# The last doubling of a triangular block inverse, made on one 64x64 quarter instead of the whole 128x128 tile

**Profile.** The page is one execution under the profiler, slowest core; times in us unless marked ns, Lnnn a source line. Parts: engine busy times, 40 slices in busy tenths (PEclk is TensorE's granted clock), DMA queues, the critical chain, the costliest instruction groups (busy, mean ns, idle before and its releaser), DMA issues. The chain is left out here.

```text
span 1065.2 us, 16930 instructions; the slowest of 8 cores (1057.4 to 1065.2 us)
## 1 busy us (share of the span) xinstructions
PE 922.6 (87%) x6744; PEld 836.8 (79%) x6744; DVE 613.1 (58%) x1288; ACT 404.9 (38%) x753; POOL 275.6 (26%) x151
## 2 busy tenths in 40 slices
PE   5999999955778778699999999988997699999995
PEld 4999999854345344689988888977997589999995
DVE  6634666553562776667777776427365466666213
ACT  4424444432227341133323322226444445444441
POOL 4311332131100100011000000003554336555662
PEclk9999999975868889699999999988998889999998
DMA  6414333417000001111111110303544245555651
GB/s 156 127 60 116 133 119 105 139 41 201 13 28 27 15 0 28 41 40 29 30 28 29 27 29 16 122 1 120 175 143 137 62 138 196 177 181 173 193 169 40
DMA packets 59822, 95.96 MB, mean 90 GB/s; under 512 B 26784, under 2 KB 37344, under 8 KB 59616
## 3 DMA queue, kind: packets, MB, share of 16 engines
q1 hardware_dynamic: 59584, 94.36, 29.0%
q0 software_dynamic: 160, 0.52, 0.2%
HBM read 82.02 MB, written 12.85 MB: 89 GB/s over the span
## 5 line engine op out<-in xcount | busy, mean ns | idle before, releaser
L1840 POOL TENSOR_TENSOR fi_wlo<-spare,fi_whi 128x1024 fp32r<-128x1024 f32 x66 | 161.8, 2468 | 190.6 <-ACT fi_whi L1862 190.6
L87 PE MATMUL fi_b<-fi_h_hi,fi_whi 128*128 128x256 f32 x480 | 138.8, 289 | 18.4 <-DVE fi_h_lo L1966 16.7
L87 PE MATMUL pr_u_ps<-pr_h_hi,pr_whi 128*128 128x258 f32 x456 | 133.4, 293 | 10.0 <-DVE pr_wlo L686 8.5
L87 PE MATMUL fi_b<-fi_h_hi,fi_wlo 128*128 128x256 f32 x480 | 137.6, 287 | 0.0
L87 PE MATMUL fi_b<-fi_h_lo,fi_whi 128*128 128x256 f32 x480 | 137.4, 286 | 0.0
L87 PE MATMUL pr_u_ps<-pr_h_lo,pr_whi 128*128 128x258 f32 x456 | 130.2, 285 | 0.0
L87 PE MATMUL pr_u_ps<-pr_h_hi,pr_wlo 128*128 128x258 f32 x456 | 130.0, 285 | 0.0
L1862 ACT ACTIVATE fi_whi<-spare 128x1024 fp32r<-128x1024 f32 (+1 forms) x100 | 103.2, 1034 | 24.2 <-PE fi_b L87 19.5
L87 PEld LDWEIGHTS fi_b<-fi_h_hi,fi_whi 128*128 128x128 f32 x480 | 93.9, 196 | 19.4 <-issue 13.4
L87 PEld LDWEIGHTS pr_u_ps<-pr_h_hi,pr_whi 128*128 128x128 f32 x456 | 87.5, 192 | 12.6 <-DVE pr_wlo L686 8.0
L1840 DVE TENSOR_TENSOR fi_wlo<-spare,fi_whi 128x1024 fp32r<-128x1024 f32 (+1 forms) x34 | 46.4, 1364 | 83.2 <-ACT fi_whi L1862 83.2
(11 more groups left out here) (321 smaller groups left out, 2132.5 us busy)
## 6 DMA issues: line engine op xcount, KB each, us to landing
spare<-w_rest SPq DMA_DIRECT2D x92, 512.0 KB, 4.0
pr_w<-w_in SPq DMA_DIRECT2D x21, 512.0 KB, 5.1
uT<-branches SPq DMA_DIRECT2D x9, 512.0 KB, 3.0
pp_work<-xT SPq DMA_DIRECT2D x16, 258.0 KB, 5.0
blocks_a<-rf_abk SPq DMA_DIRECT2D x12, 256.0 KB, 2.4
spare<-w_rest SPq DMA_DIRECT2D x8, 384.0 KB, 4.4
blocks_a<-rw_abk SPq DMA_DIRECT2D x8, 256.0 KB, 2.5
pp_up<-up_pre SPq DMA_DIRECT2D x4, 384.0 KB, 4.9
```

Of the source, the lines that this page charges most:

```text
L87: mm = pe.matmul(out, w[a](k), x[b](k), start=start and k == 0 and part == 0, stop=stop and k == kt - 1 and part == 2)
L1840: eng.tensor_tensor(w_lo[j % RING][:, 0:kt, :], view(w_s[j % RING], kt), w_hi[j % RING][:, 0:kt, :].bitcast(F32), ALU.subtract)\
```

**Old kernel.**

- median of 3 runs: 1072.02 us (1070.9 to 1075.32)
- the profiled execution: 1067.15 us
- its span on the slowest core (core 2): 1065.2 us
- spans of the 8 cores: 1057.4 to 1065.2 us
- granted TensorE clock, by core: 0.924 to 0.935 of full speed
- TensorE busy: 922.6 us, 87% of the span
- VectorE busy: 613.1 us, 58%
- ScalarE busy: 404.9 us, 38%
- GpSimd busy: 275.6 us, 26%

**Computes.**

```python
def rwkv7_scan(r, decay, k, v, a_vec, b_vec, reverse):
    def step(S, inp):
        r_t, w_t, k_t, v_t, a_t, b_t = inp
        sa = jnp.einsum('bhvk,bhk->bhv', S, a_t)
        S = S * w_t[:, :, None, :] + sa[..., None] * b_t[:, :, None, :] + v_t[..., None] * k_t[:, :, None, :]
        return S, jnp.einsum('bhvk,bhk->bhv', S, r_t)
    ...
    _, ys = lax.scan(step, s0, xs, reverse=reverse)
```

**Change tried.** On the last level the product `T` fills only the 64x64 corner that joins the two halves of the chunk. The change makes both products of that level on 64 rows, 64 columns and 64 moving columns, writes them to compact places of the PSUM bank, copies `T` without a mask, and copies the new corner into `Z` (which is zero there) in place of an addition over 128x256. `first` and `second` are the halves of the chunk in the order of the direction.

```diff
+    def quarters(r, d):
+        e = direction(r, d)
+        return half(e), half(1 - e)
...
 # VectorE, level()
+                                first, second = quarters(r, d)
+                                if part == "T" and n == END:
+                                    dve.wait_ge(pe_level.sem, pe_level.value(m, f"T{n}_{i}{d}"))
+                                    dve_level.done(dve.tensor_copy(T[i][d][second, 0:P], bank[second, 0:P]), m, f"T{n}_{i}{d}")
+                                elif part == "T":
...
                                 if part == "end":
                                     dve.wait_ge(pe_level.sem, pe_level.value(m, f"Z{n}_{i}{d}"))
-                                    z = Z[r % SZ][:, d, :]
-                                    dve_level.done(dve.tensor_tensor(z, bank[:, 2 * P:4 * P], z, ALU.add), m, f"Z{n}_{i}{d}")
+                                    dve_level.done(dve.tensor_copy(
+                                        heads(Z[r % SZ][first, d, :])[:, :, second],
+                                        bank[first, 2 * P:3 * P].rearrange("p (h n) -> p h n", h=2)), m, f"Z{n}_{i}{d}")
...
 # TensorE, level()
+                                first, second = quarters(r, d)
...
                                     for h in range(2):
-                                        mm = pe.matmul(bank[:, head(h)], ab(r, d, h), xs(h), start=True, stop=True)
+                                        if n == END:
+                                            mm = pe.matmul(bank[second, half(h)], ab(r, d, h)[first, second],
+                                                           xs(h)[first, first], start=True, stop=True)
+                                        else:
+                                            mm = pe.matmul(bank[:, head(h)], ab(r, d, h), xs(h), start=True, stop=True)
...
                                 if part == "end":
                                     pe.wait_ge(dve_level.sem, dve_level.value(m, f"T{n}_{i}{d}"))
                                     for h in range(2):
-                                        mm = pe.matmul(bank[:, head(2 + h)], tile[:, head(h)], zs(h), start=True, stop=True)
+                                        mm = pe.matmul(bank[first, 2 * P + h * HD:2 * P + (h + 1) * HD], tile[second, half(h)],
+                                                       zs(h)[second, second], start=True, stop=True)
```

More of the change, by code:

```diff
@@ L1539, in level @@
                                 bank = INV[i][d]
-                                if part == "T":
+                                first, second = quarters(r, d)
[3 more added lines that the diff above has]
+                                elif part == "T":
                                     if m == 0 and n == 0:
```

**Forecast.** The prediction took TensorE to bound the stage, busy 48.3 of 50 us at full clock. Savings of 3.2, 5.6 and 4 us over the ten groups summed to about 13 us off, giving 1059 us, range 1052 to 1067.

**Outcome.** Change in run time: -0.44%.

The kernel with the change takes 1066.38 us (median) beside 1072.94 us for the kernel before, timed together: ratio 0.9956, 95% interval 0.9938 to 0.9975. That is faster by about 4.7 us (0.44% of 1073), a third of the 13 us that were forecast. A single execution on all eight cores can be disturbed and then take up to tens of us more, and as the medians hold every execution while the ratios leave the disturbed ones out, a ratio is not the quotient of two medians. The profiled execution after took 1063.49 us, the shortest of the 20 with the change; its slowest core is core 3 with a span of 1061.6 us. The die medians of the spans went from 1061.6 and 1061.9 us to 1057.8 and 1059.6 us, and their mean granted clock from 0.929 and 0.928 to 0.923 and 0.918.

What follows compares the result with a forecast made beforehand.

Steps and rivals of the forecast that it cites:

- The terms inside the levels: Last level of ten groups: m = 0 to 3 save 0.8 us each, the next four about 1.4, the last two together 4.
- The price of the small products: Last level, each part's eight products: half price, about 0.95 us, plus 0.15, so about 1.1 us, saving 0.8.
- the passage between tile shapes: Last level, from full tiles to 64-row tiles and back: some 0.15 us per part, read from the fronts' 64-row products.
- an overlap that was forecast as a chance: Last two groups, without fronts: the two directions lie in opposite quarters and may overlap; 1.8 us or more saved each.
- T's saving does not reach the end beside pre fronts: Groups with pre fronts: VectorE masks 1.29 us before T, so "end" starts about where it does now and TensorE idles.
- as long as no wait takes its place: TensorE-bound stage: shortening TensorE's queue should shorten the kernel, on this condition; about 13 us off in sum.
- The way named for the other side: Last level: 64-column loads cost as much as 128, 20 passages at 0.15 us with new waits add 4 us; slower 0.04.

**Why the prediction was wrong.**

**The main cause.** The kernel became 4.7 us faster, not 13. At an equal clock the change saves 12.2 us in the levels of the inverse, near the 12.8 that the terms of the forecast add up to; in the mean over the eight cores it saves 10.3 us there, and it gives 6.7 of them back in the untouched "tail", the scan of the last two chunks behind the last level. There TensorE's granted clock falls to half, the 1.2 GHz level, and the same 93 matmul instructions take 23.4 us on core 3 instead of 13.5, in the median of the cores 22.3 instead of 13.5. What sets it off is a wait: TensorE stands idle for VectorE's scaled states between the last level and the next scan, 2.06 us with the change and 1.39 before. With the states made ahead of the copies in that one group, no work added, the wait is 0.2 us, the clock holds through the tail on seven of eight cores, and the ratio to the kernel before is 0.9869, as against 0.9956 for the change alone. With the wait stretched to 2.05 us in the kernel before, nothing else changed, that kernel is 0.64% slower.

**The terms inside the levels were right, at an equal clock.** The last level of each of the ten groups has two parts, a product T and the product "end" that adds it to the inverse. The forecast took 0.8 us for each of groups 0 to 3, 1.4 for each of 4 to 7 and 2 for each of 8 and 9. On core 0 the clock was at half for as long inside this stage in both profiles. There the distances from one group's first product to the next's became shorter by 0.73, 0.72, 0.72 and 0.73, by 1.07, 1.07, 1.50 and 1.51, and by 2.01 and 2.16: 2.9 + 5.15 + 4.2 = 12.2 us, for 3.2 + 5.6 + 4 forecast, and the stage went from 268.1 to 255.9 us.

**Not all of that arrived, even inside the levels.** In the mean over the cores the stage became only 10.3 us shorter. After the first 30 us of the levels the clock fell for short stretches on four cores of the profile with the change (core 4: 0.83 between 470 and 490 us, 1.00 before), and on two of the profile before.

**The price of the small products was right, its reason only in part.** Eight products were put at 1.1 us, as against 1.9: half the price for half the weight columns, and 0.15 us for the passage between tile shapes. They take 1.07 us where all lie in one quarter and 0.65 us where the two directions lie in opposite quarters, an overlap that was forecast as a chance. A weight load of 64 columns takes 135 ns in the record, one of 128 takes 192, which is shorter but not half. The Trainium skill, "TensorE: Matmul & The Clock Gate", section "LDWEIGHTS (loading the stationary operand)", says that a load's time goes by its columns and not by its rows. The trace agrees on the rows (64 rows and 128 columns take 188 ns) and in direction on the columns. The 0.15 us were read from the fronts' products, whose loads have 128 columns and which alternate between the two halves of the rows; so that reading does not show a price of the passage, no run measured it by itself, and that the two terms add up to the right sum is partly luck. "TensorEngine Tiling (Array Packing)", section "Key Properties", of the same Trainium skill says that different tiles can load weights and multiply in parallel; the 0.65 us beside 1.07 agree.

**T's saving does not reach the end beside pre fronts: right.** In the groups that also carry the front products of a pre round, VectorE's masks of 1.29 us for that front come first, TensorE idles 0.73 us, and T to "end" takes 1.87 us from start to start, as against 1.89.

**The step that failed: that a shorter queue of TensorE shortens the kernel "as long as no wait takes its place", with full clock assumed to the end.** A wait did take its place, at one spot with a large price: in the mean over the cores the tail behind it took 21.5 us instead of 14.8. The chain behind the last level is four operations of the inverse, two outputs and two states on VectorE; the change shortened the distance from the start of "end" to the next scan's first product only from 3.40 to 2.78 us, while "end" itself went from 2.00 to 0.73. The rest became idle time of TensorE, and between 1.2 and 4.1 us after the last level the clock fell on all eight cores; before the change it fell in the tail on two. The profile of the kernel before held the warning: one core had already spent 21.3 us on that tail, at a mean granted clock of 0.57, while six took 13.5.

**The way named for the other side did not happen.** It was small loads as dear as whole ones and passages between tile shapes with new waits. The loads are cheaper, and eight products with any passage took 1.07 us, not more than the 1.1 put down. A fall of the clock was not named at all.

**What stays open.** The wait does not explain all by itself. With whole products ahead of it, 2.05 us of wait brought the clock down within 3 us of the last level on three of eight cores and later on three more; with small products in the last group alone and the same wait, it fell within 4.3 us on all eight; with the change and the wait filled up to 1.19 us, three still fell. So the small products ahead seem to have a part, whose size was not measured. With groups 8 and 9 put back, the tail was 13.5 us on all cores, but the time, at a ratio of 0.9955 (0.9926 to 0.9984), was not shown to be better than the whole change. The stretches of half clock inside the levels were not followed up either: on the four cores of the profile after that have them the stage was 2 to 6 us longer than on core 0. They go with the change: in the profiles of the five kernels that have it in groups 0 to 7, they stand on 4, 3, 6, 5 and 5 of eight cores, and in those of the three that have whole products there, on 2 each. No run tells whether the idle 0.73 us between T and "end" or the small products themselves bring them.

**What to carry to other kernels.**

Where TensorE is the limit and runs at full clock, ask of a change that empties it not only what leaves its queue but where it will now stand and wait, and what comes right behind that wait: here a wait longer by 0.7 us went with a tail longer by 8.8 us in the median of the cores. Before taking work from TensorE, let the engine that it waits for do first what TensorE needs next; that reordering turned a gain of 0.44% into one of 1.3%. And read the spans and the clock of every core of the kernel before: a stretch that one core of eight already runs at half clock for the most part may stand at an edge.

**What the runs showed that was not expected.**

- Idle products made the kernel faster: eight identity products whose result nobody reads, 2.05 us of TensorE's time, took the ratio from 0.9956 to 0.9873.
- The clock did not come back as soon as TensorE was at work again: in the tail of core 3 after the change TensorE was busy 20.23 of 23.40 us, at a mean granted clock of 0.54.
- Products in opposite quarters of the array overlapped without being asked to: eight of them in 0.65 us, where eight in one quarter took 1.07.
